# A hybrid decoder layer on eight cores: the slabs' weights in blocks of 1 MB instead of 512 KB

### Which function is being tuned?

```python
proj = x @ w_in                                   # 2048 -> 18496 columns
z, xbc, dt_raw, pool_in, gate_raw = jnp.split(proj, IN_SPLITS, axis=-1)
xbc, new_conv = causal_dwconv(xbc, s_conv, conv_w, conv_b)
xs, bm, cm = jnp.split(jax.nn.silu(xbc), (D_INNER, D_INNER + N_GROUPS * D_STATE), axis=-1)
y, new_ssm = ssd_scan(xs, dt, a, bm, cm, s_ssm)   # chunked state-space scan
y_a = gated_rmsnorm(y + d_skip * xs, z, norm_w) @ w_br        # 4096 -> 2048
y_b, new_pool = pool_mix(pool_in, s_pool, start_pos, w_pool, pool_scale)
mix = (g_a * y_a + g_b * y_b) @ w_out                         # 2048 -> 2048
x1 = layer_norm(ALPHA * x + mix, ln1_g, ln1_b)
h, new_ffn = causal_dwconv(x1 @ w_up, s_ffn, fconv_w, fconv_b)  # 2048 -> 11008
x2 = layer_norm(ALPHA * x1 + (silu(hg) * hv) @ w_down, ln2_g, ln2_b)  # 5504 -> 2048
```

### What does the change do?

A block of the weights' array now has rows of 8 KB. A slab's block fills two places of the ring with one transfer, and all engines still count in steps of 1,024 columns; dt's and the tiles' blocks use the first half of their rows. Step 0 stands at place 0, step s at place s + 1, so that a pair of steps stands side by side. A load of two steps waits until both places are free, and both steps wait for the whole block. The slabs' blocks are dealt out between the tiles as before, by blocks, which are now twice as large.

```diff
-SLOT = 1024
+SLOT = 2048
+STEP = 1024
...
+def loaded_columns(b):
+    what, n, part = SLOTS[b]
+    if what != "slab":
+        return STEP
+    _, _, k_tiles, cols = SLABS[n]
+    return min(SLOT, (k_tiles - part * (SLOT // cols)) * cols)
+
+STEPS, BLOCK_OF = [], []
+for _b, (_what, _n, _part) in enumerate(SLOTS):
+    for _h in range(-(-loaded_columns(_b) // STEP)):
+        STEPS.append((_what, _n, 2 * _part + _h if _what == "slab" else _part))
+        BLOCK_OF.append(_b)
+FIRST_STEP = [BLOCK_OF.index(b) for b in range(N_SLOTS)]
+PLACE = [s + (s > 0) for s in range(N_STEPS)]
...
+        def landed(s):
+            b = BLOCK_OF[s]
+            return raw_in[PLACE[FIRST_STEP[b]] % RING], 16 * LANDED[b]
...
-            def load(s):
-                if s >= RING:
-                    sp.wait_ge(used, s - RING + 1)
-                part = slice(0, columns(s))
-                sp.dma_start(raw[:, s % RING, part], A["weights"][s, :, part]).then_inc(raw_in[s % RING], 16)
+            def load(b):
+                first, cols = FIRST_STEP[b], loaded_columns(b)
+                steps = -(-cols // STEP)
+                if PLACE[first] + steps > RING:
+                    sp.wait_ge(used, max(1, PLACE[first] + steps - 1 - RING))
+                at = PLACE[first] % RING
+                to = raw[:, at:at + steps].rearrange("p s c -> p (s c)")[:, 0:cols]
+                sp.dma_start(to, A["weights"][b, :, 0:cols]).then_inc(raw_in[at], 16)
...
-                pe.wait_ge(raw_in[s % RING], 16 * (s // RING + 1))
+                pe.wait_ge(*landed(s))
```

More of the change, by code:

```diff
@@ L119 @@
 N_SLOTS = len(SLOTS)
+def loaded_columns(b):
[9 more added lines that the diff above has]
+        BLOCK_OF.append(_b)
+N_STEPS = len(STEPS)
+FIRST_STEP = [BLOCK_OF.index(b) for b in range(N_SLOTS)]
+PLACE = [s + (s > 0) for s in range(N_STEPS)]
+LANDED = [sum(PLACE[FIRST_STEP[c]] % RING == PLACE[FIRST_STEP[b]] % RING for c in range(b + 1)) for b in range(N_SLOTS)]
 SLAB_OF = {(kind, i): n for n, (kind, i, _, _) in enumerate(SLABS)}
 OF_X = ("c", "z", "gate", "pool")
-SPLIT = [what != "slab" for what, _, _ in SLOTS]
+SPLIT = [what != "slab" for what, _, _ in STEPS]
 SPLITS = np.cumsum([0] + SPLIT).tolist()
@@ L128 @@
 TURNS = np.cumsum([0] + [not p for p in PART_SUM]).tolist()
[L129 to L138, removed]
+LAST = {(what, i): s for s, (what, i, _) in enumerate(STEPS)}
 FFN_ROWS_BEHIND = LAST["slab", SLAB_OF["out", 0]] + RING
@@ L293, in bass_hybrid_layer @@
         ring = place[0]
-        raw = sb("w_raw", [RING, SLOT])
+        raw = sb("w_raw", [RING, STEP])
         place[0] = ring
-        wlo = sb("w_low", [RING, SLOT], F32R)
-        whi = sb("w_high", [HIGHS, SLOT], F32R)
+        wlo = sb("w_low", [RING, STEP], F32R)
+        whi = sb("w_high", [HIGHS, STEP], F32R)
         con = sb("constants", [N_CON])
@@ L460, in bass_hybrid_layer @@
         FIRST, LAST_TILES = slice(0, KT - 4), slice(KT - 4, KT)
-        END = N_SLOTS + 16
+        END = N_STEPS + 16
         def heads(row, g, n):
@@ L520, in _ @@
             sp.dma_start(valid[0:N_HEADS], A["valid"]).then_inc(valid_in, 16)
-            for s in range(4, 10):
-                load(s)
+            for b in range(4, 7):
+                load(b)
             sp.dma_start(pool_rows, A["pool_rows"]).then_inc(pool_in, 16)
             sp.dma_start(state, A["state"]).then_inc(st_in, 16)
-            for s in range(10, N_SLOTS):
-                load(s)
-                if s == FFN_ROWS_BEHIND:
+            for b in range(7, N_SLOTS):
+                load(b)
+                if b == BLOCK_OF[FFN_ROWS_BEHIND]:
                     sp.wait_ge(branch_added, 4 * len(BATCHES))
@@ L588, in slab_slot @@
                 kind, i, k_tiles, cols = SLABS[n]
-                per_slot = SLOT // cols
-                pe.wait_ge(raw_in[s % RING], 16 * (s // RING + 1))
+                per_step = STEP // cols
+                pe.wait_ge(*landed(s))
                 if part == 0:
                     wait_copied(pe, n - 2)
-                for j in range(min(per_slot, k_tiles - part * per_slot)):
-                    k = part * per_slot + j
+                for j in range(min(per_step, k_tiles - part * per_step)):
+                    k = part * per_step + j
                     wait_standing(kind, i, k)
@@ L597, in slab_slot @@
                     ins = pe.matmul(acc[n % 2][at:at + slab_tokens(n), 0:cols], standing(kind, i, k),
-                                    raw[:, s % RING, j * cols:(j + 1) * cols], start=k < 2, stop=k >= k_tiles - 2)
+                                    raw[:, PLACE[s] % RING, j * cols:(j + 1) * cols], start=k < 2, stop=k >= k_tiles - 2)
                 ins.then_inc(used, 1)
@@ L609, in standing_weights @@
                     pe.matmul(out, whi[:, SPLITS[s] % HIGHS, c], x_pack[:, k, 1, :], start=False, stop=False)
-                    ins = pe.matmul(out, wlo[:, s % RING, c], x_pack[:, k, 0, :], start=False, stop=last)
+                    ins = pe.matmul(out, wlo[:, PLACE[s] % RING, c], x_pack[:, k, 0, :], start=False, stop=last)
                 ins.then_inc(used, 1)
@@ L718, in _ @@
             for s in range(END):
-                if s < N_SLOTS:
-                    what, n, part = SLOTS[s]
+                if s < N_STEPS:
+                    what, n, part = STEPS[s]
                     if what == "dt":
@@ L736, in round_high @@
             def round_high(s):
-                act.wait_ge(raw_in[s % RING], 16 * (s // RING + 1))
+                act.wait_ge(*landed(s))
                 if SPLITS[s] >= HIGHS:
                     act.wait_ge(used, SPLIT_SLOTS[SPLITS[s] - HIGHS] + 1)
-                act.activation(whi[:, SPLITS[s] % HIGHS], raw[:, s % RING], ACT.Copy).then_inc(hi_ready, 1)
+                act.activation(whi[:, SPLITS[s] % HIGHS], raw[:, PLACE[s] % RING], ACT.Copy).then_inc(hi_ready, 1)
             def x_to_back():
@@ L855, in _ @@
             for s in range(1, END):
-                if s < N_SLOTS and SPLIT[s]:
+                if s < N_STEPS and SPLIT[s]:
                     round_high(s)
@@ L873, in low_part @@
                 part = slice(0, BY_DVE)
-                dve.tensor_tensor(wlo[:, s % RING, part], raw[:, s % RING, part],
+                dve.tensor_tensor(wlo[:, PLACE[s] % RING, part], raw[:, PLACE[s] % RING, part],
                                   whi[:, SPLITS[s] % HIGHS, part].bitcast(F32), ALU.subtract).then_inc(lo_dve, 1)
@@ L1188, in low_part @@
                 pool.wait_ge(hi_ready, SPLITS[s] + 1)
-                part = slice(BY_DVE, SLOT)
-                pool.tensor_tensor(wlo[:, s % RING, part], raw[:, s % RING, part],
+                part = slice(BY_DVE, STEP)
+                pool.tensor_tensor(wlo[:, PLACE[s] % RING, part], raw[:, PLACE[s] % RING, part],
                                    whi[:, SPLITS[s] % HIGHS, part].bitcast(F32), ALU.subtract).then_inc(lo_pool, 1)
```

### What does the profiler show before the change?

One profiled execution on the slowest core, in us unless ns is written; L12 is line 12 of the kernel. 1 busy time (PEld: TensorE's weight loads), 2 busy tenths in 40 slices (PEclk: granted clock), 3 DMA queues, 4 the chain that ended last, 5 costly groups with the idle time before them and its releaser, 6 DMA issues.

```text
span 1051.8 us, 12817 instructions; the slowest of 8 cores (1046.9 to 1051.8 us)
## 1 busy us (share of the span) xinstructions
PE 898.0 (85%) x4970; PEld 447.3 (43%) x4970; DVE 301.4 (29%) x595; ACT 251.5 (24%) x393; POOL 305.7 (29%) x516
## 2 busy tenths in 40 slices
PE   5799999999999999999999867777777777776674
PEld 4476666666667656676644212111111111111111
DVE  5533455534455443544623112000000000000012
ACT  3325254243425335344421011000000000000000
POOL 1245554534444343543420002222222222200000
PEclk9899999999999999999999998999999999999898
DMA  9999999899999999989999999999999999999997
GB/s 278 342 328 327 329 286 303 271 310 315 321 320 282 314 310 323 331 277 317 296 336 320 345 327 337 326 336 331 335 334 330 332 334 325 342 321 328 335 322 295
DMA packets 92156, 335.81 MB, mean 319 GB/s; under 512 B 10240, under 2 KB 11328, under 8 KB 91712
## 3 DMA queue, kind: packets, MB, share of 16 engines
q1 hardware_dynamic: 92096, 335.00, 97.3%
HBM read 329.90 MB, written 5.06 MB: 318 GB/s over the span
## 4 chain that ended last, share of the span: by engine, by line
PE 54%; DMA 40%; SPq 2%; issue 1%; POOL 1%; DVE 1%; ACT 0%; POOLq 0%
DMA w_raw<-in_weights 40%; PE acc L597 24%; PE grp L608 7%; PE grp L609 7%; PE grp L610 7%; PE turned L620 3%; SPq L508 2%; PE ssd_a L683 1%; PE ssd_b L696 1%; POOL w_low L1190 1%; PE ssd_a L649 0%; PE ssd_c L690 0%; PE ssd_b L673 0%; PE ssd_c L673 0%; PE ssd_c L664 0%
## 5 line engine op out<-in xcount | busy, mean ns | idle before, releaser
L597 PE MATMUL acc<-w_raw,x 128*36 128x512 f32 (+1 forms) x704 | 182.1, 610 | 68.7 <-DMA w_raw<-in_weights 63.5
L608 PE MATMUL grp<-x_pack,w_high 128*128 128x258 f32 x640 | 185.6, 290 | 0.6 <-POOL w_low L1190 0.6
L609 PE MATMUL grp<-x_pack,w_high 128*128 128x258 f32 x640 | 181.7, 284 | 0.0
L610 PE MATMUL grp<-x_pack,w_low 128*128 128x258 f32 x640 | 179.6, 281 | 0.0
L597 PE MATMUL acc<-w_raw,x_back 128*50 128x512 f32 x704 | 168.2, 608 | 8.2 <-issue 8.2
L1190 POOL TENSOR_TENSOR w_low<-w_raw,w_high 128x384 fp32r<-128x384 f32 x81 | 108.8, 1349 | 224.5 <-ACT w_high L740 224.4
L608 PEld LDWEIGHTS grp<-x_pack,w_high 128*128 128x128 f32 x640 | 120.3, 188 | 28.9 <-issue 28.0
L597 PE MATMUL acc<-w_raw,hidden 128*36 128x512 f32 x344 | 93.8, 623 | 38.8 <-DMA w_raw<-in_weights 38.6
L610 PEld LDWEIGHTS grp<-x_pack,w_low 128*128 128x128 f32 x640 | 122.0, 191 | 0.0
L609 PEld LDWEIGHTS grp<-x_pack,w_high 128*128 128x128 f32 x640 | 121.1, 189 | 0.0
L597 PEld LDWEIGHTS acc<-w_raw,x 128*36 128x36 f32 x704 | 29.6, 114 | 203.3 <-DMA w_raw<-in_weights 185.6
(11 more groups left out here) (211 smaller groups left out, 754.6 us busy)
## 6 DMA issues: line engine op xcount, KB each, us to landing
w_raw<-in_weights SPq DMA_DIRECT2D x617, 512.0 KB, 14.4
x_raw<-in_x SPq DMA_DIRECT2D x4, 516.0 KB, 9.1
state_s<-in_state SPq DMA_DIRECT2D x1, 2048.0 KB, 21.9
out_ssm_p<-state_p SPq DMA_DIRECT2D x1, 2048.0 KB, 20.1
out_ssm_s<-state_s SPq DMA_DIRECT2D x1, 2048.0 KB, 19.5
w_raw<-in_weights SPq DMA_DIRECT2D x4, 256.0 KB, 19.1
constants<-in_constants SPq DMA_DIRECT2D x1, 396.0 KB, 15.2
params<-in_params SPq DMA_DIRECT2D x1, 385.0 KB, 13.8
```

Of the source, the lines that this page charges most:

```text
L597: ins = pe.matmul(acc[n % 2][at:at + slab_tokens(n), 0:cols], standing(kind, i, k), raw[:, s % RING, j * cols:(j + 1) * cols], start=k < 2 ...
L608: pe.matmul(out, whi[:, SPLITS[s] % HIGHS, c], x_pack[:, k, 0, :], start=first, stop=False)
L609: pe.matmul(out, whi[:, SPLITS[s] % HIGHS, c], x_pack[:, k, 1, :], start=False, stop=False)
L610: ins = pe.matmul(out, wlo[:, s % RING, c], x_pack[:, k, 0, :], start=False, stop=last)
```

### How long did it take before?

| what | value |
|---|---|
| median of 3 runs | 1055.11 us (1052.76 to 1131.14) |
| the profiled execution's own time | 1053.89 us |
| its span on the slowest core | 1051.8 us (the cores: 1046.9 to 1051.8) |
| TensorE matmuls | 898.0 us busy, 85% |
| VectorE, ScalarE, GpSimd | 29%, 24%, 29% |
| chain that ended last | TensorE 54%, DMA 40% (all of it loads of `w_raw`) |
| DMA | 335.81 MB in 92,156 packets, mean 319 GB/s |
| weight loads | 617 of 512 KB and 4 of 256 KB |

### What happened to the run time?

New time over old: 1.0171, so slower.

| what | before | changed |
|---|---|---|
| median | 1053.93 us (4 runs) | 1073.37 us (4 runs, 1064.32 to 1074.89) |
| ratio, with its 95% interval | | 1.0171 [1.0143, 1.0198] |
| span on the slowest core of the profiled run | 1051.8 us | 1071.8 us |
| DMA | 335.81 MB in 92,156 packets, 319 GB/s | 335.79 MB in 53,275 packets, 313 GB/s |

What follows compares the result with a forecast made beforehand. TensorE was taken to bound about 40 to 580 us, and the loads the rest to 1,020 us. Sum: 1055 - 20 + 1 = 1036, with 1035 us predicted, range 1000 to 1056.

Steps and rivals of the forecast that it cites:

- What bounds the kernel: From about 40 to 580 us TensorE bounds it, transfers having 3% to spare; behind that, to 1,020 us, the loads do.
- The first part stays: From about 40 to 580 us, bound by TensorE: no change in time, so no term in the sum.
- The gain behind the tiles: From about 580 to 1,020 us: 8 KB rows raise the rate from 331 to 347 GB/s, 440 us become 420, gain 20.
- The 347: Loads behind 580 us: a line through 198 ns (4 KB) and about 740 ns (16 KB) gives 378 ns for 8 KB, 347 GB/s.
- The way to slower that it named: First part: blocks wait for two free ring steps and whole 1 MB; engines idle, TensorE waits, 3% of 560 us: 1072 us.
- the last block lands as one: At the kernel's end: the last block arrives whole, which costs about 1 us.

### Why was the prediction wrong?

The prediction was 1035 us, and 1073.37 was measured: slower by 1.7% where a gain of 2% was forecast as likeliest. The main cause is the pitch of the tiles' rows, the distance from one row to the next in memory. The change stores all blocks in one array with rows of 8 KB, and the tiles' and dt's blocks, still 512 KB, use the first half of each: their rows of 4 KB came to lie 8 KB apart. With them side by side again ("dense") and all else as changed, the kernel took 0.9973 [0.9960, 0.9985] of the time before. On another chip the changed kernel took 1.0088 and the one with dense tiles 0.9970 of the time before, so the pitch costs 1.2% there, and the tiles' rows took 290 ns with it and 200 without. The pitch put into the kernel before, alone, made it 1.3% slower (1.0162 [1.0124, 1.0199] with an execution in which two cores had a lowered clock).

- **What bounds the kernel: right.** The prediction said that TensorE bounds the part with the tiles, where the transfers have 3% to spare, and the loads bound the rest. Because no more than 3% is to spare, slower tile rows reach the end: in the changed kernel the engines are full at 297 GB/s between 40 and 300 us on core 4, where they moved 313 before, and TensorE does 1,619 matmuls instead of 1,682.
- **"The first part stays": the step that failed.** The part with the tiles was taken as fixed, a term of nothing in the sum, because TensorE bounds it; that the transfers could become slower there was not asked. The diff showed that the distance of the tiles' rows in memory doubles, and the prediction left that out. On core 0 the last matmul with a tile's weights came 15.2 us later (541.4 instead of 526.2 us). On another chip it came 8 to 18 us later with the pitch, and about 2 us later with dense tiles. The Trainium skill, "DMA: Bandwidth & Descriptors", section "Latency and other measured facts", states that row pitches at large powers of two slow a copy down and that some KiB of padding restore the rate. It gives this for pitches from 512 KiB on. The runs here show the like at 8 KB, where no rate of its table applies, and also the cure: with the tiles' rows 12 KB apart the ratio was 0.9998 [0.9961, 1.0035].
- **The gain behind the tiles: right in kind, mis-sized.** The prediction had 20 us, from 347 instead of 331 GB/s. On core 0 it was 332 to 339 over 440 us, worth 440 x (1 - 332 / 339) = 9 us. The 347 came from a line through the times of 4 and 16 KB rows, the latter taken as 740 ns from two windows of 2 us on one core. The line held, and the point was off: over all eight cores of the trace before, the 16 KB rows that were loaded took a mean of 761 ns and the 4 KB rows behind the tiles 196, and a line through these gives 384 ns for 8 KB. After the change 8 KB rows took 381 to 384 ns there, and not 378. The reason that was given, longer rows, held too: with 1 MB blocks in rows of 4 KB the rate was 327 or 328 GB/s on all cores, with rows of 8 KB 334 to 336. The Trainium skill, "DMA: Bandwidth & Descriptors", section "Rules for kernel authors", asks for at least 1 MiB per transfer for the highest bandwidth; here 1 MB blocks with rows of 4 KB were no faster than the 328 GB/s of 512 KB blocks.
- **The way to slower that it named: there, but small.** It was that blocks of two steps starve TensorE, at 1072 us, some 17 us. That the time came out near that is chance: the reason is another. With the coarse blocks and dense tiles the part bound by TensorE ends 5 us later than before the change, on one chip. Why was not traced.
- **The rest of the 1.7%: a clock held down.** Cores 6 and 7, which set the profiled time, had a granted clock of 0.81 from about 40 to 202 us, with TensorE busy nearly throughout; 16 slab matmuls took 4.35 us there instead of 3.57. In the one execution without it the changed kernel took 1064.32 us, 1.0% more than the kernel before, and on another chip 0.9%. The kernel before had this clock on four cores of that other chip, so it needs no change of the kernel to appear. Whether the change makes it more likely on the first chip stays open.
- **The net without the pitch.** On the chip that ran all three kernels, dense tiles raised the rate behind 580 us from 328 to 334 GB/s, worth 7 us. Of this 4 go to the 1.3 MB that were missing at 580 us, and about half a us to the end, where the last block lands as one (the prediction had 1): the last weights land 15.0 to 15.2 us before the end instead of 14.3 to 14.7. That leaves 2 to 3 us; 0.3%, about 3 us, was measured, with an interval ([0.9930, 1.0011]) that includes no gain at all.

### What carries over to other kernels?

When an array's rows are made longer for some of its blocks, look at what the others become: a block that fills half of each row changes from one contiguous piece to rows at twice their distance, though its bytes and row length stay. Give blocks of another size an array of their own, or measure the pitch. And where one part of a kernel is bound by an engine with only a few per cent to spare in the transfers, a loss in the transfers there can reach the end. The change here also shows that a coarser grain of loading takes back a part of what longer rows give, here some 4 of 7 us.

### What did the runs show of the hardware that was not expected?

- Rows of 4 KB at a distance of 8 KB took a mean of 290 ns, side by side 200; the median stayed at 159 ns, so a part of the rows became much slower and not all a little. At 12 KB the rows took 202 ns, and the kernel's time was again that of before. What in the memory causes it was not tried.
- The loss falls unevenly on the cores: on one core of each pair the last tile came at 545.1 to 547.2 us, on the other at 536.9 to 538.4, against 527.6 to 531.0 before. The tiles' rows differ with it on that chip: 290 or 291 ns on the late core of each pair, 274 to 276 on the other. With the pitch alone in the kernel before, core 0 ended at 1075.4 us and the others at 1055.8 to 1062.2; in other executions other cores were the late ones.
- Granted clocks of 0.81 held for 160 us came on two cores of one chip and on four of another, in each trace on both cores of a pair (6 and 7; 0 and 1, 4 and 5), in the changed kernel and in the one before; with dense tiles they came on cores 2 and 3 of the latter chip. While cores 6 and 7 had it, cores 4 and 5 were granted the full clock.
- Among the dense tiles a slab row of 8 KB took 413 ns, beside tile rows with the pitch 384. Why, was not settled. By these means, with some 9,200 tile rows and 13,800 slab rows in the stretch, it offsets about half of what the tile rows cost (an estimate).
